# A mixer's second pass in plain fp32, and VectorE adding the gathered expert rows

### What is the reference?

```python
h = modulate(rms_norm(x, norm1_g[l]), shift1, scale1)
proj = h @ w_in[l]                                 # 1024 x 7168
...
branch_a = (jax.nn.silu(g_ret) * y_ret) @ w_ret_out[l]
...
branch_b = y_sgu @ w_sgu_out[l]
merged = jax.nn.sigmoid(gate_a) * branch_a + jax.nn.sigmoid(gate_b) * branch_b
x = x + gate1[:, None, :] * (merged @ w_out[l])
h2 = modulate(rms_norm(x, norm2_g[l]), shift2, scale2)
x = x + gate2[:, None, :] * peer(h2, ...)

def block(hb):                                     # peer, 128 tokens
    q = (hb @ w_q).reshape(T, PEER_HEADS, 2, PEER_HALF)
    s = jnp.einsum('thpc,hpnc->thpn', q, sub_keys)
    sub_s, sub_i = lax.top_k(s, K)
    ...
    expert = k1 * PEER_N_KEYS + k2                 # 8 heads x 16 picks a token
    ue = expert_u[expert]
    act = jax.nn.gelu(jnp.einsum('td,thkd->thk', hb, ue), approximate=False) * g
    ve = expert_v[expert]
    return jnp.einsum('thk,thkd->td', act, ve)
```

### What does the change do?

Pass two multiplies in plain fp32 from the raw pieces, so its casts and subtractions of weights and activations are gone, except for the last activations, which `peer` reads. The gathers use eight places instead of five during most of pass two. VectorE adds v times its weight to the sum in one instruction; ScalarE no longer scales v and GpSimd no longer adds. 95 picks are taken in pass two (57 before) and 16 in the head of `peer` (20 before), which leaves 401 for TensorE. The numbers of the schedule are changed with it.

```diff
-            if i == 0 and p.native:
-                pe.wait_ge(p.landed[p.slots[q]], 16 * (p.turns[q] + 1))
-            elif i == 0:
-                pe.wait_ge(s.split, q + 1)
+            if i == 0:
+                pe.wait_ge(p.landed[q], 16 * (p.turns[q] + 1))
             if half == 0 and n * c + i >= 3:
                 pe.wait_ge(*p.freed(*divmod(n * c + i - 3, n)))
             if c in TURNED_FOR:
                 pe.wait_ge(*p.turn_kept(TURNED_FOR[c], i, half))
             for k in range(KD // 2):
                 kk = half * KD // 2 + k
-                x = p.x_of(c, i, kk)
-                w = p.weights(q, k)
-                if p.native:
-                    mm = nc.tensor.matmul(bank(c, i), x[0], w[0], start=kk == 0, stop=kk == KD - 1)
-                else:
-                    mm = product(nc, bank(c, i), x, w, kk == 0, kk == KD - 1)
+                mm = nc.tensor.matmul(bank(c, i), p.x_of(c, i, kk), p.weights(q, k), start=kk == 0, stop=kk == KD - 1)
...
-        if not p.native and q + 1 < 2 * MIX_CHUNKS:
-            p.cast(act, q + 1)
...
-    def lower(q):
-        raw, high, low = p.ring[q % 3]
-        dve.wait_ge(s.cast, q + 1)
-        nc.vector.tensor_tensor(low, raw, high.bitcast(F32), ALU.subtract).then_inc(s.split, 1)
...
-EARLY_PICKS = 57
-POOL_PICKS = 77
-NARROW_PICKS = 18
+EARLY_PICKS = 95
+HEAD_PICKS = 111
+NARROW_PICKS = 44
...
-    order = [n % 3 for n in range(NARROW_PICKS)] + [3, 4]
-    while len(order) < POOL_PICKS + 5:
-        order.append(order[-5])
-    order += range(5, SLOTS_UV)
+    order = [(0, 1, 2, 5, 6, 7)[n % 6] for n in range(NARROW_PICKS)] + [3, 4]
+    while len(order) < WIDE_PICKS:
+        order.append(order[-8])
+    last = lambda slot: max(n for n in range(len(order)) if order[n] == slot)
+    while len(order) < HEAD_PICKS + 5:
+        order.append(min(range(5), key=last))
+    order += [8, 5, 6, 9, 7, 10, 11, 12]
     while len(order) < TOTAL_PICKS:
         order.append(order[-SLOTS_UV])
...
-def scale_picks(nc, act, k, lo, hi):
-
+def weigh_picks(nc, act, k, lo, hi):
+
+    if lo == hi:
+        return
...
-    for n in range(lo, hi):
-        v = k.slots[k.slot_of[n]][:, D:2 * D]
-        act.wait_ge(k.weighed, n + 1)
-        nc.scalar.activation(v, v, ACT.Copy, scale=k.weight[:, n:n + 1]).then_inc(k.scaled, 1)
-
-
-def add_pick(nc, core, pool, k, n):
-
-    v, total = k.slots[k.slot_of[n]][:, D:2 * D], core.x[:, 0, :]
-    pool.wait_ge(k.scaled, n + 1)
+
+
+def add_pick(nc, core, dve, k, n):
+
+    v, total, weight = k.slots[k.slot_of[n]][:, D:2 * D], core.x[:, 0, :], k.weight[:, n:n + 1]
+    dve.wait_ge(k.weighed, n + 1)
     if n == 0:
-        pool.wait_ge(k.x_kept, 16)
-        nc.gpsimd.tensor_copy(total, v).then_inc(k.taken, 1)
+        dve.wait_ge(k.x_kept, 16)
+        nc.vector.tensor_scalar(total, v, weight, None, ALU.mult).then_inc(k.taken, 1)
     else:
-        pool.wait_ge(k.taken, n)
-        nc.gpsimd.tensor_tensor(total, total, v, ALU.add).then_inc(k.taken, 1)
...
-        raw_low = over(nc, core.raw, "rest_raw_low", [P, 2, PIECE], F32R)
-        yT = over(nc, core.h, "rest_yT_high", [P, KD, tokens], F32R, skip=D), over(nc, b, "rest_yT_low", [P, KD, tokens], F32R, skip=D)
-        mT, qkT = over(nc, c, "rest_mT_high", [P, KD, tokens], F32R), over(nc, c, "rest_qkT", [P, KD, tokens])
+        yT, mT, qkT = over(nc, core.h, "rest_yT", [P, KD, tokens], skip=D), over(nc, c, "rest_mT", [P, KD, tokens]), over(nc, c, "rest_qkT", [P, KD, tokens])
...
-        two.ring = ((wide[4], core.low[:, 1, :], core.low[:, 0, :]), (wide[0], core.high[:, 0, :], raw_low[:, 0, :]), (wide[1], core.high[:, 1, :], raw_low[:, 1, :]))
-        two.weights = lambda q, k2: [part[:, k2 * BANK:(k2 + 1) * BANK] for part in two.ring[q % 3][1:]]
+        two.ring = (wide[4], wide[5], wide[0])
+        two.weights = lambda q, k2: two.ring[q % 3][:, k2 * BANK:(k2 + 1) * BANK]
...
+            def take(add, dot):
+                for n in add:
+                    add_pick(nc, core, dve, k, n)
+                for n in dot:
+                    dot_pick(nc, core, dve, k, n)
+
             def before(dve, q):
-                for n in range(REST_DOTS[q] - sum(REST_TAKEN[q]), REST_DOTS[q] - REST_TAKEN[q][1]):
-                    dot_pick(nc, core, dve, k, n)
+                take(range(dots_before(q - 1), dots_between(q - 1)) if q else (), range(dots_before(q), dots_between(q)))
 
             def beside(dve, q):
-                for n in range(REST_DOTS[q] - REST_TAKEN[q][1], REST_DOTS[q]):
-                    dot_pick(nc, core, dve, k, n)
+                take(range(dots_between(q - 1), REST_DOTS[q - 1]) if q else (), range(dots_between(q), REST_DOTS[q]))
                 if q < len(REST_ROUTE):
                     advance(two.steps, REST_ROUTE[q] - (REST_ROUTE[q - 1] if q else 0))
...
+                def head_adds(q):
+                    for n in range(HEAD_DOTS[q - 1] if q else EARLY_PICKS, HEAD_DOTS[q]):
+                        add_pick(nc, core, dve, k, n)
+
                 for q, upto in enumerate(HEAD_DOTS):
                     if q < 6:
                         low_piece(nc, core, dve, first + 1 + q // 2, q % 2, cast, q + 1)
+                    if q:
+                        head_adds(q - 1)
                     for n in range(HEAD_DOTS[q - 1] if q else EARLY_PICKS, upto):
                         dot_pick(nc, core, dve, k, n)
                     advance(routers[UNITS], HEAD_ROUTE[q])
+                head_adds(2 * UNITS - 1)
                 for _ in routers[UNITS]:
                     pass
-                for n in range(POOL_PICKS, TOTAL_PICKS):
+                for n in range(HEAD_PICKS, TOTAL_PICKS):
                     t, i = divmod(n, PICKS)
                     m = n // Q + LEAD
...
-                for n in range(EARLY_PICKS, POOL_PICKS):
-                    add_pick(nc, core, pool, k, n)
-                    while k.issued < POOL_PICKS + 5 and k.last_of[k.issued] is not None and k.last_of[k.issued] <= n:
-                        gather(k.issued)
-                        k.issued += 1
```

More of the change, by code:

```diff
@@ L979, with __init__ @@
 class Pass:
-    def __init__(self, signals, tiles, native, pieces):
-        self.s, self.tiles, self.n, self.native, self.pieces = PassSignals(*signals), tiles, len(tiles), native, pieces
+    def __init__(self, signals, tiles, pieces):
+        self.s, self.tiles, self.n, self.alone, self.pieces = PassSignals(*signals), tiles, len(tiles), len(tiles) == 1, pieces
         self.x_loaded = (self.s.x_loaded0, self.s.x_loaded1, self.s.x_loaded2)
@@ L1004, in turn_number, with kept @@
         return 2 * self.n * family + inner
+    def kept(self, k):
+        closed = 2 * self.n * CLOSED
+        if self.alone or k < closed:
+            return self.s.copied, k + 1
+        return self.s.lowered, k - closed + 1
     def turn_kept(self, family, i, half):
[L1008 to L1011, removed]
+        return self.kept(self.turn_number(family, i, half))
     def turn_bank(self, family, i, half):
@@ L1067, in score @@
             pe.wait_ge(s.copied, 2 * n)
-        elif p.native:
+        elif p.alone:
             return
-        if p.native:
+        if p.alone:
             for head in range(H):
@@ L1082, in apply @@
             pe.wait_ge(*p.freed(3, n - 1))
-        if h and not p.native:
+        if h and not p.alone:
             pe.wait_ge(s.kept_y, h)
@@ L1244, in evacuate @@
                 dve.wait_ge(p.x_loaded[i], 16)
-                if not p.native and i == 0:
+                if not p.alone and i == 0:
                     dve.wait_ge(s.rows_loaded, 48)
@@ L1272, in mixer_dve @@
     last = MIX_CHUNKS - 1
-    if not p.native:
-        p.first_lower(dve, lower)
+    if p.first_dve is not None:
+        p.first_dve(dve)
     for q, (c, half) in enumerate(p.pieces[0:2 * MIX_CHUNKS]):
-        if not p.native and q + 1 < 2 * MIX_CHUNKS:
-            lower(q + 1)
         if n > 1 and half == 0 and c and c - 1 in DVE_CHUNKS:
@@ L1307, in mixer_dve_side @@
     for i, t in enumerate(p.tiles):
-        if i == 0 and p.native:
+        if i == 0 and p.alone:
             dve.wait_ge(p.rotary_loaded, 32)
@@ L1326, in mixer_dve_side @@
     for h in range(H):
-        if h and not p.native:
+        if h and not p.alone:
             dve.wait_ge(s.summed, h)
         for tile, known in p.score_order:
-            dve.wait_ge(s.scored, H if p.native else len(p.score_order) * h + known)
+            dve.wait_ge(s.scored, H if p.alone else len(p.score_order) * h + known)
             nc.vector.scalar_tensor_tensor(p.shares(h, tile, None), p.scores(h, tile), RET_QK_DIM ** -0.5, p.decay(h, tile),
@@ L1345, in mixer_dve_side @@
         nc.vector.tensor_tensor(p.a[:, i, :], p.a[:, i, :], core.x[:, t, :], ALU.mult).then_inc(s.normed, 1)
[L1346 to L1353, removed]
         yield
@@ L1413, in mixer_pool_side @@
         yield
-    if not p.native:
```

(122 more changed lines are left out.)

112 lines of the change are left out of this document (54 added, 58 removed).

### Where does the old version spend its time?

How to read it: one execution, slowest core, us unless ns; L and a number is a source line. 1 busy time by engine, 2 the same in 40 slices (tenths; PEclk the granted TensorE clock), 3 DMA queues, 4 the chain that set the end, 5 groups by cost and what they waited for, 6 DMA issues and landing times. The chain is left out here.

```text
span 4122.3 us, 43270 instructions
## 1 busy us (share of the span) xinstructions
PE 3510.3 (85%) x15594; PEld 2397.7 (58%) x15594; DVE 2874.9 (70%) x4977; ACT 1036.0 (25%) x1866; POOL 1116.3 (27%) x920
## 2 busy tenths in 40 slices
PE   7999787668778777777999897967978999999998
PEld 3477666633223222222667776855756777877877
DVE  5367888578878887866755467666867557757775
ACT  1125555321111111110121135316842212411000
POOL 2003686464433444443000011205530000100000
PEclk9999899789999999999999998988998999999999
DMA  9964678589999999998333432129953233232321
GB/s 356 360 215 156 253 281 291 193 337 420 420 423 423 423 424 424 424 423 357 112 133 130 148 103 97 53 66 399 415 236 86 68 99 103 76 101 93 102 87 69
DMA packets 233714, 966.70 MB, mean 235 GB/s; under 512 B 21823, under 2 KB 27343, under 8 KB 153779
## 3 DMA queue, kind: packets, MB, share of 16 engines
q0 software_dynamic: 90384, 647.45, 38.9%
q1 hardware_dynamic: 138226, 307.67, 21.7%
q10 hardware_dynamic: 4900, 8.94, 0.6%
HBM read 934.55 MB, written 41.51 MB: 237 GB/s over the span
## 5 line engine op out<-in xcount | busy, mean ns | idle before, releaser
L130 DVE CAST ring_high<-ring_raw 128x2048 fp32r<-128x2048 f32 (+3 forms) x126 | 143.2, 1137 | 285.2 <-PE psum L178 235.0
L2394 ACT ACTIVATE weight<-score 128x1 f32<-128x1 f32 x435 | 88.2, 203 | 978.0 <-DVE score L1703 978.0
L176 PE MATMUL psum<-h_features,ring_high 128*128 128x512 f32 (+3 forms) x760 | 302.3, 398 | 12.4 <-DVEq L287 5.1
L177 PE MATMUL psum<-h_features,ring_high 128*128 128x512 f32 (+3 forms) x760 | 299.7, 394 | 0.0
L178 PE MATMUL psum<-h_features,ring_low 128*128 128x512 f32 (+3 forms) x760 | 299.6, 394 | 0.0
L176 PE MATMUL psum<-ring_high,h_features 128*128 128x512 f32 x672 | 275.5, 410 | 15.4 <-PEq L48 11.0
L132 DVE TENSOR_TENSOR ring_low<-ring_raw,ring_high 128x2048 fp32r<-128x2048 f32 (+3 forms) x126 | 266.4, 2114 | 9.4
L645 POOL TENSOR_SCALAR mean_var<-mean_var 128x1 f32<-128x1 f32 (+4 forms) x29 | 12.8, 443 | 948.6 <-DVEq L4479 377.4
L178 PE MATMUL psum<-ring_high,h_features 128*128 128x512 f32 x672 | 266.2, 396 | 0.0
L177 PE MATMUL psum<-ring_low,h_features 128*128 128x512 f32 x672 | 266.0, 396 | 0.0
L1703 DVE CUSTOM_DVE_ANT_0 slots_mod<-slots_mod,h_tokens 128x1024 f32<-128x1024 f32 x144 | 212.1, 1478 | 49.1 <-DMA slots_mod<-in_peer_uv,expert 47.6
(11 more groups left out here) (763 smaller groups left out, 8698.3 us busy)
## 6 DMA issues: line engine op xcount, KB each, us to landing
ring_raw<-in_w_in SPq DMA_DIRECT2D x66, 1024.0 KB, 5.3
wide<-in_w_in SPq DMA_DIRECT2D x56, 1024.0 KB, 7.2
ring_raw<-in_w_up_pairs SPq DMA_DIRECT2D x20, 1024.0 KB, 5.1
moe_entries<-in_const_zero_rows POOLq DMA_DIRECT2D x23, 512.0 KB, 4.9
row_room<-moe_entries SPq DMA_DIRECT2D x23, 512.0 KB, 11.3
moe_results<-rows_out SPq DMA_DIRECT2D x23, 512.0 KB, 7.7
ring_raw<-in_w_down SPq DMA_DIRECT2D x10, 1024.0 KB, 4.9
ada_ring<-in_w_ada SPq DMA_DIRECT2D x8, 1024.0 KB, 11.6
```

The source lines that it names most:

```text
L130: nc.vector.tensor_copy(high, whole)
L176: nc.tensor.matmul(out, a[0], b[0], start=start, stop=False)
L177: nc.tensor.matmul(out, a[0], b[1], start=False, stop=False)
L2394: nc.scalar.activation(k.weight[:, i:i + 1], k.score[:, i:i + 1], ACT.Gelu).then_inc(k.activated, 1)
```

### How fast was the old version?

| | |
|---|---|
| median of 3 runs | 4123.29 us (4119.38 to 4125.64) |
| the profiled execution | 4124.03 us |
| its span | 4122.3 us |
| mean granted clock of TensorE | 0.951 |
| PE busy | 3510.3 us (85%) |
| DVE (VectorE) busy | 2874.9 us (70%) |
| ACT (ScalarE) busy | 1036.0 us (25%) |
| POOL (GpSimd) busy | 1116.3 us (27%) |
| DMA | 966.70 MB, mean 235 GB/s |

### What was predicted before the run?

It took TensorE to hold pass two mostly, VectorE close behind, and DMA to set the gather stretch. 4123 - 84 (picks moved) + 55 (pass two) - 6 (head and entry) = 4088 us, range 4050 to 4124 us.

### Did it help?

The kernel now needs 2.6% less time.

The changed kernel took 4020.11 us (median of 4 runs, 4013.86 to 4025.68) against 4124.47 us before (4 runs, 4119.38 to 4133.54): a ratio of 0.9744, with a 95% interval of 0.9722 to 0.9767. It is 104 us faster; 35 us had been forecast. The profiled execution, the fastest of the four, has a span of 4012.1 us, 110.2 us under that of before.

What follows compares the result with a forecast made beforehand.

Steps and rivals of the forecast that it cites:

- 34 x 2.47 = 84 us: Gather stretch: 34 picks leave it (435 to 401), each 2.47 us of DMA time, so it shortens by 84 us.
- The price of a product: Pass two, TensorE: plain fp32 costs 0.86 us a product against 0.68 us in fp32r, 86 us more over 480 products.
- Of its 72 us of idle time I expect about 30 us back: Pass two, TensorE: earlier evacuations and no waits for casts return 30 us, so the pass grows by some 55 us.
- VectorE must not become the limit: Pass two: VectorE loses 40 subtractions, gains dots and additions, and stays near 380 us in a longer pass.
- GpSimd's additions: VectorE's dots took 2.03 us beside them against 1.23 us without; 95 dots and 95 additions at about 1.25 us are 238 us.
- The head: Head of the last stage and the entry: four picks and six subtractions fewer give perhaps 6 us.

### Why was the prediction wrong?

**The main cause of the 104 us.** The changed kernel takes 34 picks of experts out of the gather stretch, in which DMA sets the pace (1093.3 us for 435 picks, at a mean of 414 GB/s). That stretch shortened by 85.7 us. The picks went into pass two, the mixer's pass over token tiles 1 to 3, and it hardly grew: 454.5 to 467.3 us, though its TensorE work rose by some 85 us. The head of `peer`, the stretch between the two in which the queries of tiles 1 to 3 are projected, gave another 34.0 us.

Pass two in fp32r had not been held by TensorE's work. With a third of its matmuls left out, 109 us of work, that pass was only 16.8 us shorter. With plain fp32 in it, no preparation (casts and subtractions), and the number of early picks and GpSimd's additions as before, it took 454.0 us, the same time, with TensorE busy for 452.3 us at a granted clock of 1.00 instead of 390.3 us at 0.93.

**"34 x 2.47 = 84 us" for the picks that leave the gather stretch: right.** It was 85.7 us, at 2.51 us a pick. With 77 instead of 111 picks taken ahead of that stretch in the changed kernel, the stretch took 1093.8 us again and the kernel 4099.98 us.

**The price of a product: right.** Plain fp32 takes two records of about 0.43 us against three of 0.227 us, in pass two as in pass one. The Trainium skill, "FP8 and Floating Point Precision", section TensorE Precision Notes, counts true fp32 as four passes through the array; the trace roughly agrees, as the 0.86 us of a plain product are 3.8 times the 0.227 us of one fp32r matmul.

**The step that failed: "Of its 72 us of idle time I expect about 30 us back", so that pass two would grow by 55 us.** It grew by 12.8 us, which is 42 us of the miss. With 57 early picks the whole slack came back: in plain fp32 with VectorE adding the pass took 452.1 us, with TensorE busy for 452.07. The 38 further picks cost the other 15.2 us. In the kernel before, TensorE could have done its 1440 fp32r matmuls in 1440 x 0.227 = 327 us and its other work in some 40 us (an estimate: the 452 us of the filled plain pass less 480 x 0.86 = 413), 367 us in all. The pass took 454.5 us: 64 us were idle, and by this estimate the other 23 us are what the lower clock (0.93 on average) cost its matmuls. The forecast counted the idle time and not the lower clock, and it took the idle time for an addition to TensorE's work when it was the space that another bound left.

That bound was the work of ScalarE and VectorE for each piece of weights: cast, subtraction, and the evacuations of accumulators queued behind it on VectorE. When TensorE's work was swapped for plain fp32 with casts and subtractions kept, the pass grew by 28.2 us; without them (and with eight places for gathers instead of five) the growth was gone. How the bound divides between the casts, the subtractions and the evacuations is not shown. Only 2.9 us of TensorE's idle time in the old pass ended directly on a subtraction, and most of it on other work of VectorE.

**"VectorE must not become the limit": right.** The forecast put VectorE near 380 us of pass two, and it was busy for 355.5 us of 467.3. Its sum took the 40 old subtractions at 2.5 us; of 36 of them 24 took 2.53 us and 12 took 2.99 us.

**GpSimd's additions: the mechanism right, its place missed.** The forecast let VectorE's dots get faster once GpSimd no longer adds, and they went from 2.03 to 1.22 us. The Trainium skill, "SBUF — State Buffer", section Who interferes with whom, says that a VectorE instruction with two SBUF inputs contends with a GpSimd instruction that reads SBUF; the traces agree (dots of two SBUF inputs take 1.22 us wherever GpSimd adds nothing, and instructions with a PSUM input kept their time, 0.68 us for 512 columns). But with the additions alone moved to VectorE in the old kernel, pass two stayed at 456.4 us; what shortened was the head of `peer`, from 155.4 to 136.9 us. With plain fp32 and 95 early picks the move matters more: GpSimd adding takes 4043.1 us and VectorE adding 4020.1 us. Part of that can come from the gathers, which GpSimd issues between its additions.

**The head: mis-sized.** Forecast at 6 us with the entry, it gave 34.0 us, which is the other 28 us of the miss. With plain products but casts and subtractions kept it took 150.8 us instead of 155.4, and without them 149.5 us. VectorE adding brought it to 134.6 us, and 16 picks in it instead of 20 to 121.4 us.

**The steps of the change, one after the other.** Old kernel 4124 us; plain products with the preparation kept 4143 us; preparation gone and eight places 4110.5 us; VectorE adds 4100.0 us; 95 + 16 early picks 4020.1 us. The first three together are worth 24 us. But VectorE adding is worth as much in the old kernel alone (4099.7 us), so with 57 + 20 early picks plain products save nothing on top of it. The fourth step brings 80 us; where the picks were added while GpSimd still did the additions, they brought 67 us (4110.5 to 4043.1 us).

**What is not shown: whether fp32r could have taken the 95 picks too.** No run tried it. Two things speak against it. The three further places for gathered rows, `wide[1]` to `wide[3]`, lie where the old pass kept a raw piece and two cast ones. And VectorE, adding in the old kernel, was busy for 366.0 us of a 456.4 us pass; the 38 further picks added 92.3 us to it in plain fp32 (263.2 to 355.5 us), so by this estimate it would have been full, at 458 us.

### What carries over to other kernels?

An engine that is 86% busy need not be the bound. Idle time spread over many waits, with a mean granted clock under 1.00, can be a sign that something else sets the pace. Work added to that engine is then cheap: here 85 us of it cost 28 us with the preparation kept, and nothing without it. Ask what VectorE's in-order queue holds ahead of each evacuation, and compare the arithmetic that needs more TensorE time and no preparation. Room won so in one stretch shows no gain by itself; here it paid when it took over work from a stretch bound by DMA.

### What did the runs show of the hardware?

- Slack costs TensorE twice. With 109 us of matmuls left out of a 454.5 us pass, its idle time rose from 64 to 136 us and its mean granted clock fell from 0.93 to 0.86, while with plain fp32, no preparation and VectorE adding the same engine was busy for 452.07 of 452.1 us at a clock of 1.00.
- The gather of 128 rows of 8 KB costs 2.51 us in the stretch that DMA fills, at a mean of 413 to 414 GB/s, whether 435 picks are taken there (1093.3 us) or 401 (1007.6 us).
- GpSimd adding beside VectorE stretches a dot of 1024 columns from 1.22 to about 2.0 us on average. The subtraction of 2048 columns takes 2.29 us where GpSimd adds nothing, and 2.53 us (24 of them) or 2.99 us (12) where it adds.
